# First weight unit split in two halves, a constant copied by ScalarE during the load of x, and the early halves of values and keys multiplied before their late halves

**Profile.** One profiled execution on the slowest core, in us unless ns is written; L12 is line 12 of the kernel. 1 busy time (PEld: TensorE's weight loads), 2 busy tenths in 40 slices (PEclk: granted clock), 3 DMA queues, 4 the chain that ended last, 5 costly groups with the idle time before them and its releaser, 6 DMA issues.

```text
span 2496.2 us, 51722 instructions
## 1 busy us (share of the span) xinstructions
PE 2467.4 (99%) x20366; PEld 2452.8 (98%) x20366; DVE 1755.7 (70%) x2206; ACT 942.3 (38%) x1226; POOL 255.1 (10%) x281
## 2 busy tenths in 40 slices
PE   7999999999999999999999999999999999999998
PEld 7999999999999999999999999999999999999998
DVE  5777787778787899888888888888433323456433
ACT  5344334333433454444444444444322221233331
POOL 1120111011110000000000000000000000143000
PEclk9999999999999999999999999999999999999999
DMA  6352333233343424333333334343665443233331
GB/s 210 120 159 93 129 109 127 98 121 110 119 149 99 150 93 162 122 132 135 118 135 118 135 120 146 122 150 110 223 220 165 161 146 117 80 90 108 108 114 68
DMA packets 99886, 324.02 MB, mean 130 GB/s; under 512 B 18274, under 2 KB 18786, under 8 KB 99312
## 3 DMA queue, kind: packets, MB, share of 16 engines
q1 hardware_dynamic: 72288, 250.25, 30.4%
q0 software_dynamic: 26672, 70.69, 8.1%
q10 hardware_dynamic: 864, 2.24, 0.2%
HBM read 286.80 MB, written 40.65 MB: 131 GB/s over the span
## 4 chain that ended last, share of the span: by engine, by line
PE 82%; DVE 9%; issue 3%; DMA 3%; ACT 1%; DVEq 0%; SPq 0%; ACTq 0%
PE acc L570 15%; PE acc L574 14%; PE acc L572 14%; PE acc L774 12%; PE acc L775 12%; PE acc L773 12%; DVE tmp L1525 2%; DVE wlo L1293 1%; DMA wraw<-in_w_down 1%; DMA skew<-skew_dram 1%; DVE tmp L1298 1%; ACT whi L929 1%; DVE q_both L1410 1%; DMA hid<-in_x_tiles 1%; PE aux L619 1%
## 5 line engine op out<-in xcount | busy, mean ns | idle before, releaser
L1293 DVE TENSOR_TENSOR wlo<-wraw,whi 128x1024 fp32r<-128x1024 f32 (+1 forms) x276 | 333.5, 1209 | 361.3 <-ACT whi L929 360.8
L929 ACT ACTIVATE whi<-wraw 128x1024 fp32r<-128x1024 f32 (+1 forms) x276 | 285.2, 1034 | 667.6 <-PE acc L574 593.1
L773 PE MATMUL acc<-xb_hi,whi 128*128 128x260 f32 x1228 | 347.9, 283 | 2.3 <-DVE xb_lo_t L1692 2.3
L774 PE MATMUL acc<-xa_lo,whi 128*128 128x260 f32 x1228 | 348.7, 284 | 0.0
L775 PE MATMUL acc<-xa_hi,wlo 128*128 128x260 f32 x1228 | 348.7, 284 | 0.0
L773 PE MATMUL acc<-xa_hi,whi 128*128 128x260 f32 x1228 | 347.3, 283 | 0.6 <-DVE wlo L1643 0.6
L775 PE MATMUL acc<-xb_hi,wlo 128*128 128x260 f32 x1228 | 347.5, 283 | 0.0
L570 PE MATMUL acc<-slots_a,whi 128*128 128x260 f32 x1536 | 312.8, 285 | 0.3 <-DVE wlo L1293 0.3
L574 PE MATMUL acc<-slots_a,wlo 128*128 128x260 f32 x1536 | 308.9, 282 | 0.0
L572 PE MATMUL acc<-slots_a,whi 128*128 128x260 f32 x1536 | 308.9, 283 | 0.0
L1104 ACT ACTIVATE whi<-wraw 128x1024 fp32r<-128x1024 f32 x176 | 186.4, 1059 | 223.0 <-PE acc L775 120.7
(11 more groups left out here) (309 smaller groups left out, 5111.4 us busy)
## 6 DMA issues: line engine op xcount, KB each, us to landing
wraw<-in_w_in SPq DMA_DIRECT2D x96, 512.0 KB, 3.6
blocks<-in_w_gate SPq DMA_DIRECT2D x88, 512.0 KB, 5.9
blocks<-in_w_up SPq DMA_DIRECT2D x88, 512.0 KB, 5.3
wraw<-in_w_down SPq DMA_DIRECT2D x48, 448.0 KB, 3.4
wraw<-in_w_out SPq DMA_DIRECT2D x32, 512.0 KB, 3.6
wraw<-in_w_ple_gate SPq DMA_DIRECT2D x32, 512.0 KB, 3.5
slots_b<-f_dram SPq DMA_DIRECT2D x28, 520.0 KB, 4.5
f_dram<-sig_t POOLq DMA_DIRECT2D x22, 520.0 KB, 3.2
```

What stands on the lines that cost most here:

```text
L773: mm(to, w_h, hi, start=p == 0, stop=False)
L774: mm(to, w_h, lo, start=False, stop=False)
L929: on(whi[:, u % HILO, 0:width], wraw[:, u % RAW, 0:width], ACT.Copy).then_inc(s_whi, 1)
L1293: V.tensor_tensor(wlo[:, u % HILO, 0:width], wraw[:, u % RAW, 0:width], whi[:, u % HILO, 0:width].bitcast(F32), ALU.subtract).then_inc(s_w ...
```

**Timings so far.**

- time, median of 3 runs: 2497.94 us (2497.43 to 2499.43)
- span of the profiled execution, which is its own time: 2496.2 us
- TensorE (PE) busy: 2467.4 us, 99%
- VectorE (DVE) busy: 1755.7 us, 70%
- ScalarE (ACT) busy: 942.3 us, 38%
- chain that ended last: PE 82%, DVE 9%, issue 3%, DMA 3%, ACT 1%
- PE idle before its first matmul: 10.6 us
- PE busy share from 0 to 120 us: 0.00 until 10.60, then 3.40 of 3.40, 10.95 of 11.30 (14.00 to 25.30), 11.70 of 11.70 (25.30 to 37.00), 11.57 of 13.70 (37.00 to 50.70), 69.29 of 69.30 us

**Computes.**

```python
def mix_inputs(x, g_mix, w_in, q_norm, k_norm):
    n = rms_norm(x, g_mix)
    proj = n @ w_in
    q, k, v, hc, bc, cc = jnp.split(proj, SPLITS, axis=-1)
    hs = x.shape[:2] + (N_HEADS, HEAD_DIM)
    q = rms_norm(q.reshape(hs), q_norm)
    k = rms_norm(k.reshape(hs), k_norm)
    v = v.reshape(hs)
    return q, k, v, cc * hc, bc
...
    q, k, v, u, bc = mix_inputs(hp, g_mix[i], w_in[i], q_norm[i], k_norm[i])
    attn = dilated_attention_prompt(q, k, v, rel_bias).astype(hp.dtype)
    cy, c_new = short_conv(u, buf0, conv_w[i])
    hp = hp + mix_output(attn, bc * cy, g_attn_out[i], g_conv_out[i], w_out[i])
    hp = channel_and_ple(hp, p_prompt[i], g_ffn[i], w_gate[i], w_up[i], w_down[i],
                         g_ple[i], w_ple_gate[i], w_ple_proj[i])
```

**Patch.** Three things change in the opening and one in the order of the products. The first weight unit arrives in two halves, each with its own semaphore, each split by itself, and TensorE starts on the first half. ScalarE copies one column of a constant as soon as the constants are written, ahead of its wait for x. The second unit is now the early half of the keys, and the third the late half of the values; values and keys thus accumulate by turns in their two banks, and the second weight unit is split behind x tile 5 instead of x tile 8. VectorE copies the values out of their bank behind the additions of the third group of squares (`g == 2`), and no longer ahead of those of the second group (`g == 1`).

```diff
--- before.py
+++ after.py
@@ -95,7 +95,8 @@
 CONSTANTS = 13
 PIECES = 8
 XP = KT // PIECES
-START_SPLITS = (1, 8)
+START_SPLITS = (1, 5)
+HALF_UNIT = UNIT // 2
 X_SQUARES = (range(0, 4), range(4, 8), range(8, 12), range(12, KT))
 
 X_OF = (0, 3, 1, 4, 5, 6, 2)
@@ -356,6 +357,7 @@
     l_table, l_state = sem("table_landed"), sem("state_landed")
     l_x = [sem(f"x_tiles_landed{g}") for g in range(PIECES)]
     l_gains = sem("gains_landed")
+    l_begin, s_begin_hi, s_begin = sem("first_half_unit_landed"), sem("first_half_unit_hi"), sem("first_half_unit_split")
     s_const, s_table, s_bias = sem("constants"), sem("bias_gathered"), sem("bias_rows")
     s_xsq, s_xadd, s_vkq = sem("x_squared"), sem("x_squares_added"), sem("first_vkq_scaled")
     d_bias, d_skew, d_rows = sem("bias_stored"), sem("skew_stored"), sem("row_bias_stored")
@@ -435,18 +437,27 @@
         def load_x(g):
             sp.dma_start(hid[:, g * XP:(g + 1) * XP, :], x_tiles[:, g * XP:(g + 1) * XP, :]).then_inc(l_x[g], 16)
 
-        def pair(at, j, first=False):
+        def pair(at, j):
             for n, kind in enumerate(KINDS):
                 load(at, 2 * n, w_in, 0, KU, j + kind // P)
-                if first and n == 0:
-                    load_x(2)
                 load(at, 2 * n + 1, w_in, KU, KU, j + kind // P)
-                if first and n == 0:
-                    load_x(4)
-                    load_x(6)
-
-        load_x(0)
-        pair(FIRST, 0, first=True)
+
+        def first_pair():
+            tile = KINDS[0] // P
+            load_x(0)
+            sp.dma_start(wraw[:, 0, 0:HALF_UNIT], w_in[tile, :, 0:HALF_UNIT]).then_inc(l_begin, 16)
+            sp.dma_start(wraw[:, 0, HALF_UNIT:UNIT], w_in[tile, :, HALF_UNIT:UNIT]).then_inc(landed[0], 16)
+            load_x(2)
+            load(FIRST, 1, w_in, 0, KU, KINDS[1] // P)
+            load_x(4)
+            load_x(6)
+            for n in range(2):
+                load(FIRST, 2 + n, w_in, KU, KU, KINDS[n] // P)
+            for n, kind in enumerate(KINDS[2:]):
+                load(FIRST, 2 * n + 4, w_in, 0, KU, kind // P)
+                load(FIRST, 2 * n + 5, w_in, KU, KU, kind // P)
+
+        first_pair()
         with sp.Fori(0, KA - 1) as a:
             pair(Span(PAIR_UNITS, PAIR_UNITS, a), a + 1)
 
@@ -551,13 +562,18 @@
     def _(pe):
         mm = nc.tensor.matmul
 
-        def unit(at, u, operand, tiles, slot, first, last, ready=None, between=None, n0=0, signal=True, to=None):
-
-
-
-            pe.wait_ge(s_wlo, at.count(u))
+        def unit(at, u, operand, tiles, slot, first, last, ready=None, between=None, n0=0, signal=True, to=None, begun=False):
+
+
+
+            if begun:
+                pe.wait_ge(s_begin, 1)
+            else:
+                pe.wait_ge(s_wlo, at.count(u))
             to = acc_of(slot) if to is None else to
             for n, kt in enumerate(tiles):
+                if begun and n == KU // 2:
+                    pe.wait_ge(s_wlo, at.count(u))
                 if between:
                     between(n)
                 if ready:
@@ -693,8 +709,12 @@
                 n = g // 2
                 if g % 2 == 0 and (a is not None or n >= 2):
                     pe.wait_ge(s_read, 6 * j + (n - 1))
-                unit(at, g, mixed, range(g % 2 * KU, (g % 2 + 1) * KU), n % 2, g % 2 == 0, g % 2 == 1,
-                     (s_x, g * KU + 1) if a is None and g < 2 else None)
+                if a is None and g < 4:
+                    part = g // 2
+                    unit(at, g, mixed, range(part * KU, (part + 1) * KU), g % 2, part == 0, part == 1,
+                         (s_x, part * KU + 1) if g % 2 == 0 else None, begun=g == 0)
+                else:
+                    unit(at, g, mixed, range(g % 2 * KU, (g % 2 + 1) * KU), n % 2, g % 2 == 0, g % 2 == 1)
                 if a is None and g == 0:
                     pe.wait_ge(l_table, 32)
                     for h in range(2):
@@ -1034,12 +1054,20 @@
         for g in range(1, PIECES, 2):
             act.dma_start(hid[:, g * XP:(g + 1) * XP, :], x_tiles[:, g * XP:(g + 1) * XP, :]).then_inc(l_x[g], 16)
         act.dma_start(state_t[:, :, :], old_state).then_inc(l_state, 16)
+        act.wait_ge(s_const, CONSTANTS)
+        on(gsq[:, 0:1], ones[:, 0:1], ACT.Copy)
         act.wait_ge(l_gains, 16)
         for t in range(KT):
             if t % XP == 0:
                 act.wait_ge(l_x[t // XP], 16)
             operand_hi(t, hid[:, t, :], ROWS["mix"] + t).then_inc(s_xhi, 1)
-            if t in START_SPLITS:
+            if t == 0:
+                act.wait_ge(l_begin, 16)
+                on(whi[:, 0, 0:HALF_UNIT], wraw[:, 0, 0:HALF_UNIT], ACT.Copy).then_inc(s_begin_hi, 1)
+            elif t == START_SPLITS[0]:
+                act.wait_ge(landed[0], 16)
+                on(whi[:, 0, HALF_UNIT:UNIT], wraw[:, 0, HALF_UNIT:UNIT], ACT.Copy).then_inc(s_whi, 1)
+            elif t in START_SPLITS:
                 split(FIRST, START_SPLITS.index(t))
         split(FIRST, 2)
         split(FIRST, 3)
@@ -1424,13 +1452,10 @@
             if a is None and g == 5:
                 dve.wait_ge(d_bias, 16)
                 V.memset(u_t[:, 0:2], 0.0).then_inc(s_pad, 1)
-            if g == 1:
+            if g == 1 and a is not None:
                 dve.wait_ge(s_unit, 12 * j + 2)
-                if a is None:
-                    V.tensor_copy(halves(v_t[:, :]), acc_of(0)).then_inc(s_read, 1)
-                else:
-                    dve.wait_ge(d_v, 16 * j)
-                    scaled(v_t[:, :], 0, rstd).then_inc(s_read, 1)
+                dve.wait_ge(d_v, 16 * j)
+                scaled(v_t[:, :], 0, rstd).then_inc(s_read, 1)
             if g == 3:
                 dve.wait_ge(s_unit, 12 * j + 4)
                 if a is None:
@@ -1445,6 +1470,9 @@
                         if t > 1:
                             dve.wait_ge(s_xadd, t - 1)
                         V.tensor_tensor(x_sum, x_sum, tmp[:, t % 2, :], ALU.add).then_inc(s_xadd, 1)
+            if a is None and g == 2:
+                dve.wait_ge(s_unit, 3)
+                V.tensor_copy(halves(v_t[:, :]), acc_of(0)).then_inc(s_read, 1)
             if g == 5:
                 dve.wait_ge(s_unit, 12 * j + 6)
                 if a is None:
@@ -1558,7 +1586,15 @@
         for t in range(KT):
             dve.wait_ge(s_xhi, t + 1)
             operand_lo(t, hid[:, t, :], ROWS["mix"] + t).then_inc(s_x, 1)
-            if t in START_SPLITS:
+            if t == 0:
+                dve.wait_ge(s_begin_hi, 1)
+                V.tensor_tensor(wlo[:, 0, 0:HALF_UNIT], wraw[:, 0, 0:HALF_UNIT],
+                                whi[:, 0, 0:HALF_UNIT].bitcast(F32), ALU.subtract).then_inc(s_begin, 1)
+            elif t == START_SPLITS[0]:
+                dve.wait_ge(s_whi, 1)
+                V.tensor_tensor(wlo[:, 0, HALF_UNIT:UNIT], wraw[:, 0, HALF_UNIT:UNIT],
+                                whi[:, 0, HALF_UNIT:UNIT].bitcast(F32), ALU.subtract).then_inc(s_wlo, 1)
+            elif t in START_SPLITS:
                 split(FIRST, START_SPLITS.index(t))
         split(FIRST, 2)
         split(FIRST, 3)
```

**Forecast.** The prediction took TensorE, busy for 99% of the span, to set the time behind the opening. A fifth unit 8.4 us later, less 2.1 us of wait given back, made 6.3 us of loss: 2504 us, range 2500.3 to 2507 us.

**After the run.** New time over old: 1.0033, so close to no change.

The changed kernel takes 2505.29 us (median of 9 runs, 2502.03 to 2509.67), against 2497.43 us for the kernel before in the same session (9 runs, 2495.86 to 2499.43). The ratio is 1.0033, 95% interval 1.0024 to 1.0042: 0.33% slower, about 8 us. The profiled execution took 2504.41 us by its device time and has a span of 2502.9 us; the span is about 1.5 us shorter than the time, as it is in the other runs here.

What follows compares the result with a forecast made beforehand.

Steps and rivals of the forecast that it cites:

- The late start of the fifth unit: TensorE's fifth weight unit waits for VectorE's copy of the values, ending near 45.4 us: it starts 8.4 us later than before.
- The wait given back: TensorE's wait of 2.1 us for the sum of squares goes, as the sum is done before TensorE asks for it.
- The gain at the front: In the opening, earlier splits let the third unit start near 24.2 instead of 25.32 us; TensorE starts some 2 us sooner.
- The clock, left open to 1 or 2 us together with the load: TensorE's clock after the gap and the landing of the seventh unit's load: uncertainty of 1 or 2 us on the sum.

**Why the prediction was right, and where it was not.**

The prediction was slower, 2504 us with a range of 2500.3 to 2507 us, and the time is 2505.29 us against 2497.43 us for the kernel before. The main cause is the one that it named. The copy of the values out of their PSUM bank stands behind the additions of the third group of squares on VectorE, and the fifth weight unit overwrites that bank: TensorE stands still for 6.7 us before it. With this copy alone moved back, the changed kernel takes 2497.84 us (ratio to before 1.0001, 0.9992 to 1.0010); with this copy alone made late, the kernel before takes 2504.93 us (ratio 1.0039, 1.0023 to 1.0054). Both directions give the whole difference, so it is shown and not only argued.

- **The late start of the fifth unit was right, its exact place in part by luck.** The prediction put it at 45.4 us, from the additions' old end of 45.7 us less about 1 us, plus a copy of 0.7 us; it starts at 45.41 us. What sets it is a chain without TensorE: the seventh unit's bytes land at 39.4 us, then come its split on ScalarE and on VectorE, four additions of 3.1 us, and the copy, 44.67 + 0.69 = 45.36 us. The prediction had this chain come about 1 us earlier than before because the splits ahead of it would. They did not: the split of the third unit ended at 25.5 us (25.3 before), and the seventh unit's load started at 32.0 us, 0.6 us later than before. Its bytes came 0.9 us earlier all the same, because the load took 7.4 us instead of 8.9 us. Two other traces have 8.2 and 8.5 us for this load. At 8.2 to 8.9 us the fifth unit would have started 0.8 to 1.5 us later, an estimate. What made the load short here was not tried.
- **The wait given back was right.** The wait of 2.1 us for the sum of squares is gone, since the additions are done long before TensorE asks for them.
- **The gain at the front was wrong in sign.** The prediction had the third unit start at 24.2 us, 1.1 us earlier than before, as soon as its split is done; it starts at 27.03 us, 1.7 us later, and 1.5 us behind its split. The step that failed is that the second unit's split, moved ahead of the wait for x tile 8, would bring all later splits forward. It was put ahead of x tiles 6 and 7 as well, its bytes came only at 15.3 us, and everything stood behind it: ScalarE split tile 8 at 17.5 us instead of 16.5 us, and TensorE waited 2.6 us for tile 6, which the first unit needs. With that split put two tiles later, the third unit's split ended at 24.1 us and the unit started at 24.19 us, as predicted.
- **That error cost little or nothing**, because the front ends in a wait. TensorE reached the fifth unit at 38.7 us instead of 35.9 us and stood for 6.7 us instead of over 9 us, and the start of the fifth unit stayed where the copy put it. With the second unit's split two tiles later the wait was 9.1 us and the eighth unit started at 66.96 us, against 66.99 us. The time was then 2503.02 us (ratio to before 1.0025, 1.0015 to 1.0034, against 1.0033, 1.0024 to 1.0042), so a cost of some 2 us is not excluded by the times.
- **The clock, left open to 1 or 2 us together with the load, came out as a small gain.** Behind the wait of 6.7 us TensorE runs at half clock (granted clock 0.51 from 45 to 51 us, the lower of its two levels, 1.2 GHz), and its next two units take 14.0 us instead of 11.7 us: 2.3 us lost. But the kernel before has the same behind its wait of 2.1 us, and from its sum of squares to its eighth unit it takes 10.6 us where the kernel after takes 7.5 us: 3.1 us given back. So 8.5 - 2.1 + 2.3 - 3.1 = 5.6 us, against the 5.7 us that the eighth unit is late. The trace ends 6.7 us late: another 0.9 us were added between the eighth unit and the gated layer, where the granted clock from 640 to 720 us was 0.98 against 1.00 before. What caused that fall was not tried. Near 700 us TensorE has the same two waits, of 1.6 and 1.4 us, in all six traces. The clock falls there in the three with the new order of units, and not in the kernel before, with the late copy alone or with the new opening alone. With one trace of each, it stays open whether the order does it.

**What to carry to other kernels.**

When products take turns in few accumulation banks, the read that frees a bank is as urgent as a matmul: look for what stands ahead of it on the engine that does it, and above all for work there that waits for a transfer. Here four additions and the split of a unit still in flight stood ahead of a copy of 0.69 us that could run at 35 us, and the place of this copy was worth about 8 us (2504.93 against 2496.99 us with nothing else changed). An earlier first matmul (2.0 us here, with a time of 2499.56 against 2496.99 us when nothing else was changed) is worth nothing while a later wait (for the operands, or for the bank) ends at the same moment; follow the shift from one wait to the next, and count only what is left behind the last of them.

**What the runs showed of the hardware that was not expected.**

- An earlier start can be spent at half clock. With the halved first unit and the early constant alone, the first matmul came at 8.64 us and pairs of matmuls took 0.43 us until 17.6 us; the kernel before started at 10.60 us and was at 0.24 us a pair from 13.7 us on. Its second unit started at 19.47 us, the other's at 20.35 us. The granted clock's column reads 1.00 at the very start of both, so there only the pace of the matmuls shows it. The Trainium skill, "TensorE: Matmul & The Clock Gate", Part 1, says that the array starts throttled and that activity releases it, at a point that varies between runs. The traces agree: with the late copy alone, whose opening is that of the kernel before, the half pace lasted from 10.88 to 15.3 us instead of 10.60 to 13.5 us. So the 9 us are one trace's; in the three other traces with the first unit in halves it lasted some 5 us.
- A wait of 0.71 us for TensorE at the sum of squares was followed by a granted clock of 0.54 for the next 3.3 us, much as the waits of 2.1 and 6.7 us were (0.52 and 0.51). In the changed kernel the same sum came without a wait, and the clock stayed at 1.00 (54 to 61 us).
- A load of 512 KB issued in two halves had its last byte later. Split by ScalarE as soon as they were there, the whole first unit was taken up at 8.2 and 8.5 us in two traces of the old form; its halves at 7.1 to 7.6 us and at 9.7 to 10.2 us in four traces of the new form. The bytes moved in the first 12 us were nearly the same (3.36 MB before, 3.40 MB after). The second half was issued 0.5 us behind the first (1.92 and 1.45 us), which is less than the delay; what made the rest was not tried.
- The copied constant did bring ScalarE's table load forward, from 4.99 to 4.43 us, ahead of its wait for the first tiles of x; but x tile 0 was split only 0.46 us earlier (5.83 instead of 6.29 us), since ScalarE was still issuing its loads until 4.4 us. The Trainium skill, "ScalarE: Activation LUTs", "What ACT_TABLE_LOAD costs", gives 1283 ns for the load, and the trace agrees.
